# Squares and half of the low parts change engine, and the gate rows move up a block, in a Strassen MLP

**Trace summary.** How to read it: one execution, slowest core, us unless ns; L and a number is a source line. 1 busy time by engine, 2 the same in 40 slices (tenths; PEclk the granted TensorE clock), 3 DMA queues, 4 the chain that set the end, 5 groups by cost and what they waited for, 6 DMA issues and landing times.

```text
span 997.2 us, 12512 instructions
## 1 busy us (share of the span) xinstructions
PE 927.8 (93%) x4373; PEld 768.9 (77%) x4373; DVE 684.9 (69%) x1016; ACT 466.2 (47%) x818; POOL 412.6 (41%) x379
## 2 busy tenths in 40 slices
PE   0679999998999999999999979998999999999997
PEld 0668877887778888787887868887887888888886
DVE  4986999987855577665566564544588666779784
ACT  1354655566655554644544535443444444332340
POOL 6444545545433262988788867851000000000001
PEclk9898999999999999999999989999999999999999
DMA  9744332311512350665455433446998728896881
GB/s 328 288 156 146 91 102 84 107 34 51 162 47 83 98 176 11 212 218 171 158 174 193 143 114 138 158 138 213 360 350 302 251 74 260 269 322 197 279 286 54
DMA packets 91982, 174.48 MB, mean 175 GB/s; under 512 B 9288, under 2 KB 26256, under 8 KB 91920
## 3 DMA queue, kind: packets, MB, share of 16 engines
q1 hardware_dynamic: 90704, 173.05, 51.6%
q10 hardware_dynamic: 1216, 0.63, 0.3%
HBM read 135.90 MB, written 37.75 MB: 174 GB/s over the span
## 4 chain that ended last, share of the span: by engine, by line
PE 66%; DVE 15%; DMA 7%; POOL 4%; ACT 4%; issue 2%; SPq 1%; ACTq 0%; POOLq 0%; DVEq 0%
PE psum L1876 21%; PE psum L1878 21%; PE psum L1877 21%; DMA down_raw<-in_w_mlp_out 5%; PE psum L1872 2%; DMA small<-in_attn_sinks 2%; DVE acc L1079 1%; POOL squares L1763 1%; DVE xh L1155 1%; DVE pT_lo L1181 1%; ACT probs L735 1%; DVE down_operands L1598 1%; DVE acc L1374 1%; DVE slots L1192 1%; SPq L590 1%
## 5 line engine op out<-in xcount | busy, mean ns | idle before, releaser
L1876 PE MATMUL psum<-down_operands 128*128 128x512 f32 x448 | 175.5, 392 | 3.9 <-DVE down_operands L1598 3.9
L1878 PE MATMUL psum<-down_operands 128*128 128x512 f32 x448 | 175.0, 391 | 0.0
L1877 PE MATMUL psum<-down_operands 128*128 128x512 f32 x448 | 175.0, 391 | 0.0
L989 ACT CAST down_operands<-down_raw 128x1024 fp32r<-128x1024 f32 x96 | 100.8, 1054 | 156.9 <-PE psum L1878 55.3
L1598 DVE TENSOR_TENSOR down_operands<-down_raw,down_operands 128x1024 fp32r<-128x1024 f32 x93 | 112.2, 1221 | 34.8 <-ACT down_operands L989 33.5
L1864 POOL TENSOR_TENSOR y_second<-y_second,y_first 128x512 f32<-128x512 f32 x3 | 4.2, 1429 | 303.5 <-DVE y_first L1651 303.5
L1876 PE MATMUL psum<-h2T,w_operands 128*128 128x512 f32 x272 | 108.4, 399 | 7.0 <-DVE up_temps L1538 5.1
L1878 PE MATMUL psum<-h2T,w_operands 128*128 128x512 f32 x272 | 106.7, 392 | 0.0
L1877 PE MATMUL psum<-h2T,w_operands 128*128 128x512 f32 x272 | 106.6, 392 | 0.0
L1876 PEld LDWEIGHTS psum<-down_operands 128*128 128x128 f32 x448 | 84.5, 189 | 23.6 <-DVE down_operands L1598 6.2
L1825 POOL TENSOR_TENSOR w_operands<-raw,w_operands 128x512 fp32r<-128x512 f32 x56 | 83.4, 1490 | 42.0 <-ACT w_operands L941 42.0
(11 more groups left out here) (243 smaller groups left out, 1994.9 us busy)
## 6 DMA issues: line engine op xcount, KB each, us to landing
down_raw<-in_w_mlp_out SPq DMA_DIRECT2D x160, 256.0 KB, 4.4
down_raw<-act_scratch SPq DMA_DIRECT2D x112, 256.0 KB, 3.4
raw<-in_w_ada SPq DMA_DIRECT2D x32, 512.0 KB, 4.6
raw<-in_w_mlp_in SPq DMA_DIRECT2D x32, 512.0 KB, 4.9
act_scratch<-act_quads_a SPq DMA_DIRECT2D x64, 256.0 KB, 2.2
act_scratch<-act_quads_b SPq DMA_DIRECT2D x48, 256.0 KB, 3.5
slots<-in_w_ada SPq DMA_DIRECT2D x8, 512.0 KB, 13.1
xh<-in_x SPq DMA_DIRECT2D x8, 512.0 KB, 6.6
```

The lines of the kernel that those rows point to most:

```text
L989: nc.scalar.copy(o[:, 0, :, :], r[:, 0:2, :]).then_inc(op2_hi, 1)
L1876: mm(o, wh, ah, start=first, stop=False, skip_group_check=adds)
L1877: mm(o, wh, al, start=False, stop=False, skip_group_check=adds)
L1878: return mm(o, wl, ah, start=False, stop=last, skip_group_check=adds)
```

**Starting point.**

| what | value |
|---|---|
| timed runs, median (lowest to highest) | 996.1 us (994.74 to 998.93) |
| profiled execution: its time, its span | 998.93 us, 997.2 us |
| TensorE matmul busy | 927.8 us, 93% |
| VectorE, ScalarE, GpSimd busy | 684.9, 466.2, 412.6 us |
| mean granted TensorE clock | 0.987 |
| longest wait of TensorE from 200 us on | 5.1 us, for `up_temps` of line 1538 (U2) |
| other waits of TensorE for VectorE from 200 us on | 2.9 and 1.0 us for `down_operands`, 1.3 us for line 1545 (C22) |

**Computes.**

```python
# x (1, 1024, 1024) f32, w_mlp_in (1024, 4096), w_mlp_out (4096, 1024), all f32
h2 = rms_norm(h_res, norm2_g[l]) * (1.0 + sc2) + sh2
ff = jnp.square(jax.nn.relu(h2 @ w_mlp_in[l])) @ w_mlp_out[l]
h_res = h_res + g2 * ff          # g2: one of the six outputs of c_act @ w_ada + b_ada
```

**Modification.** The three squares of A22, A12 and A21 in a block, before a relu and a square on ScalarE, become one fused operation each on VectorE, right behind the sum that makes the quadrant (`relu_square`). In the down stage the low parts of all even steps are made by GpSimd, where before it made those of steps 0, 2 and 4 and VectorE all others. The gate's rows are made and kept one block earlier. The store of A12 in the last block comes ahead of the load of step 4, and the high and low part of head weight A12 are made a little later.

```diff
--- before.py
+++ after.py
@@ -296,7 +296,6 @@
         h2_half = [sem("h2_half0"), sem("h2_half1")]
 
         g2_in = sem("g2_in")
-        act_relu, act_kept = sem("act_relu"), sem("act_kept")
         x2_kept = [sem("x2_kept0"), sem("x2_kept1"), sem("x2_kept2")]
         t_made, t4_made, t3_made, t_hi, t_lo = sem("t_made"), sem("t4_made"), sem("t3_made"), sem("t_hi"), sem("t_lo")
         head_hi, head_lo_pool, head_lo_dve = sem("head_hi"), sem("head_lo_pool"), sem("head_lo_dve")
@@ -336,8 +335,7 @@
                      (1, "C12"): 3, (1, "C22"): 5}
         HEAD_QUAD = {"C11": "A11", "C21": "A12", "C12": "S1", "C22": "A22"}
         UP_NEXT = ("P1", "P5", "P6", "P2", "P7", "P4", "P3")
-        MIX = ("U2", "U3", "C22", "C21", "C12", "S3", "S1", "S2", "S4")
-        SQUARES = ("A22", "A12", "A21")
+        MIX = ("U2", "U3", "C22", "A22", "C21", "A12", "C12", "A21", "S3", "S1", "S2", "S4")
         W1_SUMS = ("S1", "S2", "S3", "S4")
         DOWN = ("P1", "P6", "P2", "P7", "P5", "P4", "P3")
         W2_LOADS = {"P1": ("B11",), "P6": ("B22", "B12", "B11"), "P2": ("B21",), "P7": (), "P5": ("B12", "B11"),
@@ -373,9 +371,6 @@
         def mix_count(b, name):
             return len(MIX) * (b - HEAD) + MIX.index(name) + 1
 
-        def quad_kept(eng, b, name):
-            eng.wait_ge(act_kept, len(SQUARES) * (b - HEAD) + SQUARES.index(name) + 1)
-
         def kept_count(b):
             return b - HEAD + 1
 
@@ -411,13 +406,8 @@
             if step_name(n) in ("P6", "P5", "P4"):
                 eng.wait_ge(w2_summed, sum(step_name(m) in ("P6", "P5", "P4") for m in range(n + 1)))
 
-        POOL_STEPS = (0, 2, 4)
-
         def op2_made(eng, n):
-            if n in POOL_STEPS:
-                eng.wait_ge(op2_lo_pool, POOL_STEPS.index(n) + 1)
-            else:
-                eng.wait_ge(op2_lo_dve, n + 1 - sum(m < n for m in POOL_STEPS))
+            eng.wait_ge(op2_lo_dve if n % 2 else op2_lo_pool, n // 2 + 1)
 
         class Chain:
 
@@ -567,8 +557,6 @@
             def store_quad(b, quad):
                 if quad == "A11":
                     sp.wait_ge(c11_kept, kept_count(b))
-                elif quad in SQUARES:
-                    quad_kept(sp, b, quad)
                 else:
                     sp.wait_ge(up_mixed, mix_count(b, quad))
                 q = QUADS.index(quad)
@@ -624,9 +612,9 @@
                 if b + 1 == NBLK:
                     load_step(3)
                 store_quad(b, "A22")
+                store_quad(b, "A12")
                 if b + 1 == NBLK:
                     load_step(4)
-                store_quad(b, "A12")
             for quad in ("S3", "S1", "S2", "S4"):
                 store_quad(NBLK - 1, quad)
             for n in range(RAWS2, STEPS):
@@ -963,15 +951,6 @@
                 act.wait_ge(act_stored[0], 16 * b)
                 nc.scalar.activation(act_quad("A11"), upt[:, 1, :], ACT.Square).then_inc(c11_kept, 1)
 
-            def square_quad(b, name):
-
-                n = len(SQUARES) * (b - HEAD) + SQUARES.index(name) + 1
-                a = act_quad("S1" if name == "A21" else name)
-                act.wait_ge(up_mixed, mix_count(b, {"A22": "C22", "A12": "C21", "A21": "C12"}[name]))
-                nc.scalar.activation(a, a, ACT.Relu).then_inc(act_relu, 1)
-                act.wait_ge(act_relu, n)
-                nc.scalar.activation(a, a, ACT.Square).then_inc(act_kept, 1)
-
             def hi_step(n):
 
                 raw2_landed(act, n)
@@ -993,8 +972,6 @@
                     hi_mix(i + 1, 0)
                 if i == 3:
                     shift_attn(NT - 1, 1)
-                if i == 7:
-                    hi_head(0, "A12")
                 make_h2_half(i - 1)
                 hi_h2(i - 1, 0)
                 hi_h2(i - 1, 1)
@@ -1003,6 +980,7 @@
                 if i == 6:
                     hi_head(0, "A11")
                 if i == 7:
+                    hi_head(0, "A12")
                     hi_head(0, "A21")
                     hi_head(0, "A22")
                 square_x2(i)
@@ -1031,13 +1009,7 @@
             for b in range(HEAD, NBLK):
                 last = b + 1 == NBLK
                 for n, name in enumerate(UP_NEXT):
-                    if name == "P4":
-                        square_quad(b, "A22")
-                    if name == "P3":
-                        square_quad(b, "A12")
                     if name == "P1":
-                        if b > HEAD:
-                            square_quad(b - 1, "A21")
                         keep_first(b)
                         if b == HEAD:
                             for c_ in ("C11", "C21", "C12", "C22"):
@@ -1049,7 +1021,6 @@
                     elif n not in (1, 6):
                         hi_step((0, 0, 1, 2, 3, 4)[n])
 
-            square_quad(NBLK - 1, "A21")
             for n in range(5, STEPS):
                 hi_step(n)
                 if n == NBLK + 4:
@@ -1524,6 +1495,10 @@
             def mixed(b, name):
                 dve.wait_ge(up_mixed, mix_count(b, name))
 
+            def relu_square(b, quad):
+                a = act_quad(quad)
+                v.scalar_tensor_tensor(out=a, in0=a, scalar=0.0, in1=a, op0=ALU.max, op1=ALU.mult).then_inc(up_mixed, 1)
+
             def stored(b, quad):
                 dve.wait_ge(act_stored[QUADS.index(quad)], 16 * b)
 
@@ -1543,17 +1518,23 @@
                 stored(b, "A22")
                 mixed(b, "U3")
                 v.tensor_tensor(act_quad("A22"), bank(o + 2), u3, ALU.add).then_inc(up_mixed, 1)
+                mixed(b, "C22")
+                relu_square(b, "A22")
                 dve.wait_ge(up_done, up_count(b, "P4"))
                 stored(b, "A12")
                 v.tensor_tensor(act_quad("A12"), u3, bank(o + 3), ALU.subtract).then_inc(up_mixed, 1)
+                mixed(b, "C21")
+                relu_square(b, "A12")
                 if b + 1 == NBLK:
                     lo_step(1)
                 dve.wait_ge(up_done, up_count(b, "P3"))
                 stored(b, "S1")
                 v.tensor_tensor(act_quad("S1"), bank(o + 2), u2, ALU.add).then_inc(up_mixed, 1)
+                mixed(b, "C12")
+                relu_square(b, "S1")
                 dve.wait_ge(c11_kept, kept_count(b))
                 stored(b, "S3")
-                quad_kept(dve, b, "A21")
+                mixed(b, "A21")
                 v.tensor_tensor(act_quad("S3"), act_quad("A11"), act_quad("S1"), ALU.subtract).then_inc(up_mixed, 1)
                 v.tensor_tensor(act_quad("S1"), act_quad("S1"), act_quad("A22"), ALU.add).then_inc(up_mixed, 1)
                 stored(b, "S2")
@@ -1566,8 +1547,8 @@
                     add_g2(b - HEAD)
                 elif b == HEAD + KD:
                     bias_g2()
-                elif HEAD + KD + 2 <= b < HEAD + KD + 4:
-                    keep_g2(b - HEAD - KD - 2, 3 if b % 2 else 7)
+                elif b < HEAD + KD + 3:
+                    keep_g2(b - HEAD - KD - 1, 3 if b % 2 else 7)
 
             def sum_step(n):
 
@@ -1637,7 +1618,7 @@
             for n in range(STEPS):
                 if n + 2 < STEPS:
                     sum_step(n + 2)
-                if n > 1 and n not in POOL_STEPS:
+                if n % 2 and n > 1:
                     lo_step(n)
                 if n % NBLK == 4 and n > NBLK + 4:
                     gather(n // NBLK - 1)
@@ -1845,11 +1826,11 @@
                 if i <= NK:
                     lo_h2(i - 1, 0)
                     lo_h2(i - 1, 1)
-                if i == 7:
-                    lo_head("A12")
                 root_x2(i)
                 if i == 6:
                     lo_head("A11")
+                if i == 7:
+                    lo_head("A12")
                 if i > NK:
                     lo_h2(i - 1, 0)
                     lo_h2(i - 1, 1)
@@ -1857,7 +1838,7 @@
                 sum_w1(b)
                 for name in UP_NEXT:
                     lo_w1(b, name)
-            for n in POOL_STEPS:
+            for n in range(0, STEPS, 2):
                 lo_step(n)
             for j in range(3):
                 pool.wait_ge(y_mixed, Y_COUNT["Y12g", j])
@@ -2170,8 +2151,8 @@
                     pe.wait_ge(up_mixed, mix_count(b - 2, {"P6": "U3", "P5": "C12", "P4": "C21"}[name]))
                 if b == HEAD and name in ("P5", "P6", "P7", "P4"):
                     pe.wait_ge(t_lo, {"P5": 1, "P4": 2, "P6": 3, "P7": 4}[name])
-                if b in (HEAD + KD + 3, HEAD + KD + 4) and name == "P4":
-                    pe.wait_ge(mod_taken, b - HEAD - KD + 2)
+                if b in (HEAD + KD + 2, HEAD + KD + 3) and name == "P4":
+                    pe.wait_ge(mod_taken, b - HEAD - KD + 3)
                 w = w1op[:, w1_slot(b, name), :, :, :]
                 for k in range(NK):
                     if name in ("P5", "P6", "P4"):
@@ -2223,7 +2204,7 @@
             for b in range(HEAD, NBLK):
                 for name in UP_NEXT:
                     up_product(b, name)
-                    n = b - HEAD - KD - 2
```

(1 more changed line is left out.)

**Predicted.** The prediction took TensorE to bound both MLP stages. From 996 us it added 1 (chain to U2), 2 (GpSimd delays), 2.5 (gate rows) and 1.5 (down stage) for 1003 us, range 995 to 1013.

**Effect.** The edit cost 3.2% of the run time.

| | before | after |
|---|---|---|
| timed runs, median (lowest to highest) | 997.5 us (994.74 to 999.1) | 1028.1 us (1027.61 to 1029.88) |
| ratio after to before, 95% interval | | 1.0315 (1.0292 to 1.0337) |
| span of the profiled execution | 997.2 us | 1024.4 us |
| TensorE, VectorE, ScalarE, GpSimd busy | 927.8, 684.9, 466.2, 412.6 us | 932.7, 754.1, 414.2, 554.2 us |

The account below looks back on a forecast made before the run.

Parts of the forecast that it names:

- GpSimd's rate suffices: Down stage: GpSimd takes 53 more low parts at about 2.41 us, one in two steps of 2.74 us.
- the size of the slowing: Down stage: GpSimd's low parts slow VectorE, busy 16.81 of 20 us, and free raw buffers later: plus 1.5 us.
- The rival: Down stage, idle GpSimd run: loss comes from GpSimd's 2.40 us against VectorE's 1.22; at most 1000 us; no chance given.
- TensorE bounds both MLP stages: TensorE busy 49.7 of 50 us in the up stage, 19.98 of 20 in the down stage; product delays cost fully.
- The squares: Up stage: plus 1 us through the chain to the next U2 and 2 us through delayed weight operands.
- The chain: Up stage, C12 to next block's U2: grows some 0.2 us, about 1 us over the blocks just in time.
- The step that three more operations would make GpSimd late: Up stage: three more VectorE operations cost GpSimd 0.7 us each; delayed weight operands cost TensorE 2 us in all.
- The room that the prediction gave GpSimd: Up stage: GpSimd busy 41.85 of 50 us, so 3.3 us free in a block of 20.5.
- The gate rows: Gate matmul waits for the 7.29 us bias ahead of P2, whose 2.7 us hide none of it: plus 2.5 us.
- The strongest way to the other side: Squares at 0.69 us and no remaining waits before down operands: about 994 us; faster given 0.12.

**Why the prediction was wrong.**

**The main cause: VectorE's work on two SBUF inputs stands still while GpSimd works in SBUF.** With nothing changed but the low parts of even steps, moved to GpSimd, the kernel took 1015.4 us in place of 997.2: 18.2 us, where the whole change costs 31. The prediction allowed 1.5 us. It reasoned that GpSimd's rate suffices, 2.41 us in two steps of 2.74, and that VectorE is slowed and raw buffers come free later, but only a little. The first half is true: GpSimd mostly waits for the high parts (155.9 us in all). The step that failed is the size of the slowing. A low part on VectorE that meets one of GpSimd's does not share with it, it stands until the other is through: 3.43 us for a low part of 1.22, and each of the 15 lengthened ones ended 1.08 or 1.09 us after the end of a GpSimd operation. In P6 and P4 VectorE has in two steps four sums of 0.69 us and its low parts. Before, that was 4 x 0.69 + 2 x 1.22 = 5.2 us of the 5.5 that two steps last. After, where each of GpSimd's operations is met, it is 4 x 0.69 + 1.22 + 2.40 = 6.4 us (an estimate from these rows; from one such low part to the next passed 6.44 us, 752.05 to 758.49). Moving a low part away took 1.22 us off VectorE and put up to 2.40 us of standing on it. The rows for this sum (0.69, 1.22, 2.41, 2.74) were all there before the change. Of TensorE's 12.1 us of waits for these operands 11.3 stand in those two products, and it is at 20.00 of 20 us in P2, P7 and P5, where VectorE has slack.

In the whole change the low parts weigh less than alone: from the last U2 to the end passed 340.1 us against 328.7, 11.4 us more, where with the low parts moved alone it was 17.5 us more. Part of the difference is a wait of 2.9 us at the start of the down stage, which is at most 1.0 us in the kernels where VectorE makes squares; the rest is open.

The rival, that GpSimd's longer latency frees the raw buffers late, is not needed for the size: with all low parts left on VectorE and useless GpSimd operations of the same shape beside them, which nobody waits for, the kernel took 1017.6 us, 20.1 us more. How much the latency adds in the changed kernel is not shown. The Trainium skill, "SBUF — State Buffer", section "Who interferes with whom", has a VectorE instruction with two SBUF inputs contend with a GpSimd instruction that reads SBUF, and calls the shared port pair an exclusive lock. The trace agrees for the blocking: 3.43 us where 1.22 was alone, beside an operation that ended 1.1 us before it.

**TensorE bounds both MLP stages.** Right, and so every wait counts: TensorE's waits at the four places rose from 9.0 to 33.1 us, 24 of the 27 us by which the two profiled executions differ; a lower mean granted clock (0.984 for 0.987) makes up about 3 us more (an estimate).

**The squares.** Predicted was a chain to the next U2 longer by 0.2 us, 1 us in all, and 2 us through GpSimd's delays. The chain was the right one and mis-sized: it grew by 1.37 us, from 10.11 to 11.48, in a block with a piece of the gate sum, and TensorE waited for U2 seven times. A21's square took 1.81 us, not the 1.63 of its neighbour, and a second effect was missed: the S3 sum behind it had taken 0.69 us and now took 1.57. Before, S3 started at the same moment as GpSimd's first weight sum (460.76 us), 0.17 us after GpSimd's last operation, and GpSimd's sum took 1.84 us; now GpSimd's sum starts first and takes 1.54 us. With all three squares moved and nothing else the kernel took 1003.85 us (plus 6.6), and with the squares of A22 and A12 moved but A21's left on ScalarE 994.6 us against 997.5. So the cost comes with A21's square. The step that three more operations would make GpSimd late fell: it was busy 166.1 us between 400 and 600 us against 167.7, and TensorE waited for none of its low parts. The room that the prediction gave GpSimd was also a little large: a block lasted 19.4 us (547.13 to 566.53) and not 20.5.

**The gate rows.** Predicted 2.5 us; with the rows one block earlier and nothing else the kernel took 998.2 us against 997.2, plus 1.0 (ratio 0.9998 to 1.0023), so not clear of nothing. The mechanism is seen: the wait stands before the gate matmul and not before P7, 6.0 for 5.1 us. The size was off for two reasons: the bias took 6.21 us there, not the 7.29 that the sum took as fixed, and the old wait held U2's 0.74 us behind the bias, which the new one does not. 5.1 + 2.7 - 1.08 - 0.74 gives the 6.0.

**What the prediction left out.** The high and low part of head weight A12, "a little later" in the description, got no term in the sum. This part without the others took the kernel to 1003.3 us, 6.1 us more (3.8 to 8.4 by its interval): TensorE waited 4.3 us for GpSimd's low part, which now stands behind a norm factor that itself waits for ScalarE, and then ran 10 us at a granted clock of 0.83. It cost as much as the squares. The store of A12 ahead of the load of step 4 got no term either, and no run had it alone.

**The strongest way to the other side.** The prediction named 994 us, with squares at an uncontended 0.69 us and fewer waits for down operands. It rested on the same missing point. Beside GpSimd's work A21's square took 1.81 or 1.82 us in 12 of 14 blocks, and with half of the low parts off VectorE TensorE's waits for down operands rose from 3.9 to 17.3 us.

**What to carry to other kernels.**

Work moved from VectorE to GpSimd may be no relief, as here, where VectorE's other work reads two operands from SBUF at that time: count for VectorE what stays, plus the full GpSimd time that falls beside it (here 6.4 us for 5.5 available, from rows of the kernel before). When an operation moves to another engine, ask what stands behind it and at whose idle moment it used to run: two of three squares were free, with the third the cost was 6.6 us. And give every hunk of a diff a term, the small reorderings too: here a cast on ScalarE and a subtraction on GpSimd, each moved by a few lines, cost 6.1 us.

**What the runs showed of the hardware that was not expected.**

- The loser of a turn is shown as busy. VectorE's low part is recorded with 3.43 us, of which about 2.2 us are standing, so its busy share stays high (85 of 100 us in P6 and P4) when work has been taken from it. Compare the spread of one group: 1.21 to 1.23 us before, 1.21 to 3.45 after.
- A GpSimd operation that computes nothing of use, in 53 places, cost a TensorE-bound kernel 20.1 us.
- Eight operations of 128x128 on VectorE (the bias) took 7.29, 6.21 and 5.19 us in three kernels; five, four and three of GpSimd's operations fell beside them.
- A single wait of 4.3 us came with a loss of 6.1: behind it the granted clock was 0.83 over 10 us. Behind the waits for U2 of up to 1.5 us in the up stage (400 to 550 us) it stayed at 1.00.
